# The order of TensorE around the expert sort: the sort's transpose ahead of the second shared down product, the first expert's products ahead of the last two

### What is the reference?

```python
h = rms_norm(x, norm_ffn_g[l]) * (1.0 + sc2) + sh2
x = x + g2 * moe_ffn(h, w_router[l], router_bias[l], ...)

def moe_ffn(h, ...):                         # t: 512 tokens x 1024
    scores = jax.nn.sigmoid(t @ w_router)    # 64 experts, top 4 of 8 groups, then top 8
    ...
    for e0 in range(0, N_EXPERTS, EXPERT_BLOCK):
        hg = jnp.einsum('nd,edf->nef', t, w_gate[sl])      # 1024 -> 256 for each expert
        hu = jnp.einsum('nd,edf->nef', t, w_up[sl])
        hw = jax.nn.silu(hg) * hu * combine[:, sl, None]
        routed = routed + jnp.einsum('nef,efd->nd', hw, w_down[sl])
    shared = (jax.nn.silu(t @ ws_gate) * (t @ ws_up)) @ ws_down
    return (routed + shared)
```

### What was edited?

On TensorE the transpose of `found` and the small product behind it move ahead of `shared_hT(1)` and `shared_down(1)`. `shared_gu` is cut into two halves, gate and up; for the fourth tile the transposes of expert 0's rows stand between them. Expert 0's gate and up products move ahead of `shared_down(2)`, and expert 1's row transposes ahead of `shared_hT(3)` and `shared_down(3)`. ScalarE and VectorE get the matching order: the casts and low parts of the first two experts move ahead of some of the shared expert's work. No instruction is added or left out.

```diff
@@ -837,13 +837,16 @@
             last.then_inc(rt_mm, 1)
 
 
+            def shared_half(t, m):
+                for c in range(C):
+                    last = pe.matmul(bank[4 + t % 2][:, m * FF:(m + 1) * FF], h2T[:, c, t * P:(t + 1) * P], (ws_g, ws_u)[m][:, c, :], start=(c == 0), stop=(c == C - 1))
+                return last
+
             def shared_gu(t):
                 if t >= 2:
                     pe.wait_ge(shw_ok, t - 1)
-                for m, w in enumerate((ws_g, ws_u)):
-                    for c in range(C):
-                        last = pe.matmul(bank[4 + t % 2][:, m * FF:(m + 1) * FF], h2T[:, c, t * P:(t + 1) * P], w[:, c, :], start=(c == 0), stop=(c == C - 1))
-                last.then_inc(sgu_mm, 1)
+                shared_half(t, 0)
+                shared_half(t, 1).then_inc(sgu_mm, 1)
 
             def shared_hT(t):
                 pe.wait_ge(shw_ok, t + 1)
@@ -936,24 +939,26 @@
             pe.wait_ge(wsd_ok, FC)
             shared_down(0)
             shared_gu(2)
-            shared_hT(1)
-            shared_down(1)
 
             pe.wait_ge(found_ok, 1)
             pe.transpose(bank[1][:, 0:P], found[:], ident[:]).then_inc(found_tr, 1)
             pe.wait_ge(foundT_ok, 1)
             pe.wait_ge(flip_set, 1)
             pe.matmul(bank[1][:, P:P + NE], flip[:], found_T[:, NE:2 * NE], start=True, stop=True).then_inc(flip_mm, 1)
-            shared_gu(3)
-            shared_hT(2)
-            shared_down(2)
+            shared_hT(1)
+            shared_down(1)
+            pe.wait_ge(shw_ok, 2)
+            shared_half(3, 0)
             pe.wait_ge(src_ok, 1)
             rows_T_of((None, 0))
+            shared_half(3, 1).then_inc(sgu_mm, 1)
+            shared_hT(2)
+            pe.wait_ge(sh_ok, 2)
+            gate_up_of((None, 0))
+            shared_down(2)
+            rows_T_of((None, 1))
             shared_hT(3)
             shared_down(3)
-            pe.wait_ge(sh_ok, 2)
-            gate_up_of((None, 0))
-            rows_T_of((None, 1))
             gate_up_of((None, 1))
             pe.wait_ge(lmat_ok, 1)
             pe.matmul(bank[6][:, 0:2 * MAXX], ones[0:MAXX, :], lmat[0:MAXX], start=True, stop=True).then_inc(list_mm, 1)
@@ -1285,14 +1290,14 @@
             shared_hT_copy(0)
             shared_silu(2)
             shared_hT_copy(1)
+            act.wait_ge(src_ok, 1)
+            rows_high_of((None, 0))
             shared_silu(3)
             shared_hT_copy(2)
-            act.wait_ge(src_ok, 1)
-            rows_high_of((None, 0))
+            gate_up_high_of(0, (None, 1))
+            rows_high_of((None, 1))
             shared_hT_copy(3)
             act.wait_ge(shw_ok, T)
-            gate_up_high_of(0, (None, 1))
-            rows_high_of((None, 1))
             gate_up_high_of(1, (None, 1))
             down_high_of((None, 0))
             silu(0, 0, 0)
@@ -1712,9 +1717,10 @@
             link(dve.scalar_tensor_tensor(later[:], found_T[:, 0:NE], 0.0, bank[1][:, P:P + NE], ALU.is_equal, ALU.mult))
             link(dve.tensor_tensor(later[:], later[:], found_T[:, 0:NE], ALU.add))
             dve.tensor_scalar(src_tab[:], later[:], -1.0, LAST, ALU.mult, ALU.add).then_inc(src_ok, 1)
+            gate_up_low_of(0, (None, 0))
             shared_out(1)
-            gate_up_low_of(0, (None, 0))
             gate_up_low_of(1, (None, 0))
+            rows_low_of((None, 0))
             shared_hidden(3)
 
             dve.wait_ge(pos_mm, 1)
@@ -1741,11 +1747,10 @@
                 last = dve.tensor_scalar(lmat[0:MAXX, s, :], ident[0:MAXX, 0:MAXX], lcol[0:MAXX, s:s + 1], None, ALU.mult)
             last.then_inc(lmat_ok, 1)
             dve.wait_ge(lmat_ok, 1)
+            gate_up_low_of(0, (None, 1))
             shared_out(2)
-            rows_low_of((None, 0))
+            rows_low_of((None, 1))
             shared_out(3)
-            gate_up_low_of(0, (None, 1))
-            rows_low_of((None, 1))
             gate_up_low_of(1, (None, 1))
             down_low(0, 0)
             dve.wait_ge(shT_tr, T)
```

### What did one profiled run look like?

How to read it: one execution, slowest core, us unless ns; L and a number is a source line. 1 busy time by engine, 2 the same in 40 slices (tenths; PEclk the granted TensorE clock), 3 DMA queues, 4 the chain that set the end, 5 groups by cost and what they waited for, 6 DMA issues and landing times.

```text
span 1029.9 us, 14081 instructions
## 1 busy us (share of the span) xinstructions
PE 943.8 (92%) x4259; PEld 718.0 (70%) x4260; DVE 832.5 (81%) x1288; ACT 596.4 (58%) x1050; POOL 262.3 (25%) x179
## 2 busy tenths in 40 slices
PE   1899999996998889999999999999999999899995
PEld 1654675675886668777878777778677777676774
DVE  4898767443559669999999999999898989898884
ACT  4215354675022157777777777777676757576661
POOL 1000000540002104243444342333333333232322
PEclk9999999998998999999999999999999999999997
DMA  9996200400157379999999999999999999999982
GB/s 349 397 381 246 82 0 21 164 1 11 41 194 302 114 293 386 373 382 361 357 373 377 370 352 353 357 348 343 365 350 325 329 357 347 350 365 348 360 261 32
DMA packets 93680, 286.26 MB, mean 278 GB/s; under 512 B 19496, under 2 KB 20008, under 8 KB 92752
## 3 DMA queue, kind: packets, MB, share of 16 engines
q1 hardware_dynamic: 71424, 248.04, 63.7%
q0 software_dynamic: 19056, 36.89, 13.9%
q10 hardware_dynamic: 3168, 0.94, 0.4%
HBM read 282.50 MB, written 37.88 MB: 311 GB/s over the span
## 4 chain that ended last, share of the span: by engine, by line
PE 32%; SPq 30%; DMA 24%; DVE 6%; issue 5%; ACT 3%; POOL 0%; POOLq 0%; DVEq 0%; ACTq 0%
SPq L466 20%; DMA out<-oute,src_tab 19%; SPq L471 10%; PE bank L649 6%; PE bank L610 4%; PE bank L612 4%; PE bank L611 4%; PE bank L705 3%; DMA w_gu<-in_w_exp_up 2%; PE bank L743 2%; PE bank L762 2%; PE bank L862 1%; DMA x_sb<-in_x 1%; PE bank L845 1%; PE bank L753 1%
## 5 line engine op out<-in xcount | busy, mean ns | idle before, releaser
L1642 DVE TENSOR_TENSOR gu_low<-w_gu,gu_high 128x1024 fp32r<-128x1024 f32 (+1 forms) x256 | 267.4, 1086 | 24.5 <-ACT gu_high L1234 21.8
L1234 ACT CAST gu_high<-w_gu 128x1024 fp32r<-128x1024 f32 (+1 forms) x256 | 229.9, 952 | 82.4 <-DMA w_gu<-in_w_exp_up 42.8
L566 POOL DMA_INDIRECT out<-oute,src_tab x64 | 127.2, 1988 | 417.8 <-DMA out<-oute,src_tab 309.9
L610 PE MATMUL bank<-gu_high,xeT_high 128*128 128x512 f32 x448 | 182.6, 408 | 7.2 <-DVE xeT_low L1642 7.1
L612 PE MATMUL bank<-gu_high,xeT_low 128*128 128x512 f32 x448 | 176.4, 394 | 0.0
L611 PE MATMUL bank<-gu_low,xeT_high 128*128 128x512 f32 x448 | 175.9, 393 | 0.0
L1642 DVE TENSOR_TENSOR d_low<-w_d,d_high 128x1024 fp32r<-128x1024 f32 x128 | 150.5, 1217 | 3.5 <-ACT d_high L1240 3.5
L1240 ACT CAST d_high<-w_d 128x1024 fp32r<-128x1024 f32 x128 | 128.1, 1049 | 39.5 <-DMA w_d<-in_w_exp_down 23.0
L610 PE MATMUL bank<-d_high,hwT_high 128*128 128x512 f32 x256 | 107.4, 420 | 5.9 <-DVE hwT_low L1642 5.6
L560 POOL DMA_INDIRECT xe<-h_rows,src_tab x64 | 96.1, 1502 | 51.0 <-DVE src_tab L1714 24.9
L610 PEld LDWEIGHTS bank<-gu_high,xeT_high 128*128 128x128 f32 x448 | 84.7, 189 | 26.3 <-issue 6.3
(11 more groups left out here) (297 smaller groups left out, 1344.0 us busy)
## 6 DMA issues: line engine op xcount, KB each, us to landing
w_gu<-in_w_exp_gate SPq DMA_DIRECT2D x128, 512.0 KB, 8.4
w_gu<-in_w_exp_up SPq DMA_DIRECT2D x128, 512.0 KB, 18.6
w_d<-in_w_exp_down SPq DMA_DIRECT2D x128, 512.0 KB, 11.5
ada_w<-in_w_ada SPq DMA_DIRECT2D x8, 2048.0 KB
first_w<-in_w_ada SPq DMA_DIRECT2D x3, 2048.0 KB, 23.2
w_out<-in_w_out SPq DMA_DIRECT2D x2, 2048.0 KB, 9.8
w_lat_sb<-in_w_in SPq DMA_DIRECT2D x1, 2688.0 KB, 23.2
x_sb<-in_x SPq DMA_DIRECT2D x1, 2048.0 KB, 14.0
```

Source lines behind the costliest of these rows:

```text
L566: pool.indirect_dma_start(out_rows, bass.IndirectOffsetOnAxis(ap=rows, axis=0), oute[i][:], None, bounds_check=last_row, oob_is_err=False, ...
L610: pe.matmul(dst, xh, wh, start=start, stop=False)
L1234: act.copy(gu_high[half][:, m, 0:SPLIT[half]], w_gu[half][i][:, m, 0:SPLIT[half]]).then_inc(gu_high_ok[half], 1)
L1642: return dve.tensor_tensor(low, whole, high.bitcast(F32), ALU.subtract)
```

### How fast was the old version?

| | before |
|---|---|
| median of 3 runs | 1029.61 us (1028.05 to 1035.42) |
| the profiled execution's own time | 1031.68 us |
| its span in the trace | 1029.9 us |
| TensorE matmuls busy | 943.8 us (92%) |
| VectorE busy | 832.5 us (81%) |
| ScalarE busy | 596.4 us (58%) |
| GpSimd busy | 262.3 us (25%) |
| HBM over the span | 311 GB/s |
| chain that ended last | PE 32%, DMA queue of SyncE 30%, DMA 24%, DVE 6% |

### Faster or slower?

| | before | after |
|---|---|---|
| median, 20 runs each | 1032.49 us (1027.14 to 1035.42) | 1036.34 us (1032.60 to 1040.01) |
| the profiled execution's own time | 1031.68 us | 1032.60 us |
| its span in the trace | 1029.9 us | 1030.8 us |
| TensorE matmuls busy | 943.8 us (92%) | 946.0 us (92%) |
| VectorE busy | 832.5 us (81%) | 830.9 us (81%) |

The account below looks back on a forecast made before the run. It took the handover order among TensorE, ScalarE and VectorE as the bound, then a chain of scatters with DMA engines full. 1029.6 + 0 (path) + 1 (late loads) = 1030.5 us as written, range 1024 to 1037 us.

Parts of the forecast that it names:

- The start of the loads: Expert 3's weight loads, issued once x is stored, at 368.69 us before: 7 us later, at about 376 us.
- the last addition to x: End of the shared expert's work: predicted near 372 us, where it ended at 364.72 us before.
- most of it to be caught up: 0 to 2 us: DMA engines, full from 372 to 400 us: time lost to expert 3's late loads mostly recovered, costing 0 to 2 us.
- the scatters: Behind the changed stretch: a chain of scatters, one after the other, 9.59 us each, sets the pace.
- The row table: Sort's transpose, taken from behind the second shared down product, could run about 4 us earlier; the table was ready at 346.31 us.
- expert 0's products: On TensorE, ahead of the last two shared down products: start some 9 us earlier, at about 354 us.
- the late loads unrecovered would give 1036 us: Slower case: expert 3's load delay is not caught up, giving 1036 us; no separate chance, slower by over 1% had 0.09.
- VectorE's list of work: From expert 1's low weights, at about 372.0 instead of 371.86 us, the list is unchanged: path gains about 0 us, within 1.5.
- the low part of the hidden rows: In VectorE's unchanged list, at 380.88 us before; releases expert 0's down product and later the scatters; about 0 us gained.

### Why was the prediction wrong?

The main cause: the change makes expert 3's weight loads start 5.3 us later, and the DMA engines, which are full from there on (mean share 1.01 up to 1000 us), never get that time back. The kernel was slower by a ratio of 1.0044 (1.0029 to 1.0059), about 4.5 us. Times of after are compared with those of before below with 1.97 us added, because its execution was ahead by so much before anything that was reordered.

**The start of the loads was foreseen.** The loads wait until the last tile of x is stored, since their buffers lie over x. The change puts the last two shared down products behind expert 0's products, so the last addition to x ends 5.4 us later and the loads begin 5.3 us later, where the prediction had about 7 us for both.

**The step that failed: "most of it to be caught up: 0 to 2 us".** Its reason was that these weights are needed only near 388 us. That much held: up to 568 us ScalarE, their first user, is not seen to wait for weights in after. But room at the first use does not bring lost transfer time back. A late start is caught up only where the transfers are faster than their users, and they are not. From 372 to 1000 us the windows of before and after (stretch, length, busy us of PE, PEld, DVE, ACT and POOL, granted clock, DMA share, GB/s) are

```profile
372.00:1000.00 628.00, 603.99 (x2775) 474.96 (x2775) 580.64 (x741) 449.34 (x739) 213.43 (x121) 1.00 1.01 356
```

```profile
372.00:1000.00 628.00, 602.61 (x2752) 471.27 (x2751) 574.80 (x736) 439.12 (x732) 211.12 (x122) 1.00 1.01 357
```

The DMA engines are full (share 1.01) and deliver the same 356 and 357 GB/s, whatever the engines do. VectorE's timeline has one line for the hidden rows of each expert. Those of experts 12, 21, 27 and 63 (counted from 0) in before are

```profile
491.09 0.48 DVE L1666 SCALAR_TENSOR_TENSOR hw<-bank,slots,sgate 128x256 f32<-128x256 f32 x1
...
577.44 0.48 DVE L1666 SCALAR_TENSOR_TENSOR hw<-bank,slots,sgate 128x256 f32<-128x256 f32 x1
...
636.96 0.48 DVE L1666 SCALAR_TENSOR_TENSOR hw<-bank,slots,sgate 128x256 f32<-128x256 f32 x1
...
1010.22 0.48 DVE L1666 SCALAR_TENSOR_TENSOR hw<-bank,slots,sgate 128x256 f32<-128x256 f32 x1 [1.01 <-ACT sgate L1259]
```

and in after

```profile
486.47 0.48 DVE L1671 SCALAR_TENSOR_TENSOR hw<-bank,slots,sgate 128x256 f32<-128x256 f32 x1
...
572.83 0.47 DVE L1671 SCALAR_TENSOR_TENSOR hw<-bank,slots,sgate 128x256 f32<-128x256 f32 x1
...
636.60 0.48 DVE L1671 SCALAR_TENSOR_TENSOR hw<-bank,slots,sgate 128x256 f32<-128x256 f32 x1
...
1011.03 0.48 DVE L1671 SCALAR_TENSOR_TENSOR hw<-bank,slots,sgate 128x256 f32<-128x256 f32 x1 [1.11 <-ACT sgate L1264]
```

From expert 12 to 21 both took 9.6 us for each expert; from 27 to 63 it took 10.4 us in both. Each expert needs six loads of 512 KB and at most 0.58 MB of gathers and scatters, 3.7 MB; at 9.6 us that would be an estimated 388 GB/s, more than the 356 that come. So the engines eat up the weights that were loaded ahead, until the loads set the pace. When the stock is gone is told by ScalarE's first wait for weights, in after and then in before:

```profile
569.22 2.00 ACT L1239 CAST gu_high<-w_gu 128x1024 fp32r<-128x1024 f32 x2 [1.00 <-DMA w_gu<-in_w_exp_up]
```

```profile
815.87 2.00 ACT L1234 CAST gu_high<-w_gu 128x1024 fp32r<-128x1024 f32 x2 [0.81 <-DMA w_gu<-in_w_exp_up]
```

With the 1.97 us added, after is 2.6 us ahead at expert 12 and still at 21, 1.6 us behind at 27, and 2.8 us behind at the end: it ran ahead on a stock that was smaller by the 5.3 us, and lost its lead within six experts when that was used up. (These are two single executions, and that of after is the shortest of its 20.) Before slows down too, from about 620 us, without a wait of ScalarE for weights until 816 us; what sets its pace in between was not settled.

**That the loads have fallen behind can be read from SyncE's queue long before the stock is gone.** The timeline of before, then of after, from 442 us on:

```profile
443.94 0.81 SPq L471 DMA_DIRECT2D w_d<-in_w_exp_down  x2
447.01 0.33 SPq L466 DMA_DIRECT2D w_gu<-in_w_exp_gate  x1
447.44 0.51 SPq L466 DMA_DIRECT2D w_gu<-in_w_exp_up  x1
```

```profile
439.15 4.67 SPq L466 DMA_DIRECT2D w_gu<-in_w_exp_gate  x1
443.91 1.01 SPq L466 DMA_DIRECT2D w_gu<-in_w_exp_up  x1
445.10 2.64 SPq L471 DMA_DIRECT2D w_d<-in_w_exp_down  x2
448.37 2.52 SPq L466 DMA_DIRECT2D w_gu<-in_w_exp_gate  x1
```

Before issues a load of 512 KB in 0.33 to 0.51 us, as soon as a buffer is free; after needs 1 to 4.7 us for such a load in these lines, since the queue is still behind. Summed over the rows from 400 to 450 us, issuing took 11.9 us in before and 42.8 us in after; in before it first reaches 47 us in the 50 us from 600 us. In the same way the chain that ended last goes through this queue from 411 us on in after, and from 636 us on in before; up to there it goes mostly through the scatters, which the prediction took as the pace of everything behind. The waits of the queue say the same: the loads of before waited for buffers that TensorE had still in use (102.4 us in 45 waits and 42.0 us in 24 between 340 and 1025 us), those of after hardly ever (the two rows give what was waited for, us in total, times and the longest):

```profile
SPq L343 <- PE bank L612: 8.0, 5, 2.4
SPq L343 <- PE bank L891: 3.9, 3, 1.9
```

ScalarE waited for gate and up weights 68.9 us instead of 37.0 and for down weights 59.0 us instead of 23.0. The Trainium skill, in DMA: Bandwidth & Descriptors, section Specifications, gives about 358 GB/s as the limit of HBM for one core. The means of 356 and 357 GB/s here lie close to it. But stretches of 4 us in before reached 415 GB/s, so no run here shows that this limit is what binds; what is shown is that the DMA engines were busy throughout (share 1.01).

**It is the loads, not the new order of the engines.** In the kernel before, with nothing changed but a wait that makes the loads 10.8 us late, the time rose by 9.0 us (ratio 1.0088, 1.0058 to 1.0119). In the changed kernel, with every compute engine in the new order and only 2 MB of expert 4's weights loaded ahead of expert 3's while the DMA engines were mostly idle (share 0.37 from 338 to 372 us in after), it fell to 0.9993 of before (0.9972 to 1.0013), while the same kernel without that swap, its loop on SyncE rearranged alike, stayed at 1.0033 (1.0014 to 1.0053). The two delays, 5.3 and 10.8 us, cost 4.5 and 9.0 us. With intervals of 3.0 to 6.1 and 6.0 to 12.3 us, and delays read from one trace each, whether the whole of a delay is paid or somewhat less stays open. With only the sort's transpose moved, loads start as in before and the ratio was 1.0019 (0.9990 to 1.0048): no harm shown, none excluded.

**What was right.** The row table came 4.4 us earlier (about 4 was said), and expert 0's products started 9.5 us earlier (some 9). The prediction also named the mechanism that held, as a rival: "the late loads unrecovered would give 1036 us". That this figure meets the measured 1036.34 us is in part luck, since it put a delay of about 7 us on a base of 1029.6 us, where the delay was 5.3 us and the base of 20 runs 1032.49 us.

**What was mis-sized.** VectorE's list of work was put at 0 us, within 1.5; it moved up by 1.7 us, and the low part of the hidden rows by 2.0 us, since the last addition to x ended at 370.1 us (with the 1.97 us added) and not at 372. That gain is real and stood at 2.6 us at expert 21, but it lies on engines that wait for weights later, and none of it is seen at the end. For the late loads the prediction allowed 0 to 2 us and put 1 us into its sum; they cost about 4.5 us, with the gain on the engines already in it.

### What carries over to other kernels?

Where the DMA engines are full from some point to the end and the users could go faster, the start of that stream is on the path that sets the end, and a microsecond there is worth nearly one at the end (5.3 us cost about 4.5 here, 10.8 us about 9), while an earlier start of the engines, 2.0 us here, was worth nothing. Before an order is changed, look for what releases the first load of the stream, here the store of x whose place the buffers take; whether a queue has slack is told by its issue slices and by whether it waits for buffers, not by the share alone. If the release must be late, put loads that need something else ahead of it in the queue, as 2 MB of expert 4's weights did here.

### What did the runs show of the hardware?

The issue slice of one and the same 512 KB load was 0.33 us in before and up to 4.67 us in after, near 440 us, when the transfers had fallen behind. The Trainium skill, in Perfetto Trace Analysis, section What "DMA-bound" means, reads an issuing track that is solid with DMA slices as the sequencer being the limit, by generating descriptors. Here the same load was issued in 0.33 us in before, so its length in after is not the work of issuing it; that it is back-pressure from loads still queued is inferred. The busy share of the DMA engines does not tell the two apart. The windows from 400 to 450 us of before and after end in a share of 1.04 both, though issuing took 11.9 and 42.8 us in them:

```profile
400.00:450.00 50.00, 48.70 (x230) 38.60 (x229) 47.33 (x61) 37.06 (x62) 17.15 (x10) 1.00 1.04 378
```

```profile
400.00:450.00 50.00, 49.59 (x233) 39.30 (x232) 48.37 (x62) 37.72 (x62) 18.36 (x10) 1.00 1.04 379
```

TensorE's clock fell for a short time in the trace of after and not in that of before. The windows of after, from 375 to 386 us, have the granted clock behind the five busy times:

```profile
375.00:378.00 3.00, 0.59 (x3) 0.54 (x4) 3.00 (x7) 1.61 (x6) 0.00 (x0) 1.00 0.92 294
378.00:382.00 4.00, 4.00 (x14) 3.15 (x12) 0.71 (x2) 0.00 (x0) 0.00 (x0) 0.58 1.04 412
382.00:386.00 4.00, 4.00 (x20) 3.29 (x20) 3.89 (x5) 3.20 (x4) 1.78 (x1) 1.00 1.01 407
```

Ahead of it TensorE had waited 2.4 us for VectorE; before waited 1.8 us at the same place and kept the full clock. That the longer wait made the difference is not shown: in the kernel before with only the loads made late, and in the one with only the sort's transpose moved, the wait was 1.8 us as well, and the clock fell, as their windows from 378 to 382 us show:

```profile
378.00:382.00 4.00, 2.32 (x6) 1.86 (x7) 2.99 (x8) 1.48 (x6) 0.00 (x0) 0.67 0.92 305
```

```profile
378.00:382.00 4.00, 2.16 (x7) 1.61 (x7) 3.36 (x8) 1.85 (x7) 0.00 (x0) 0.72 1.03 418
```

At the lower level, 1.2 GHz, a matmul came every 0.43 us instead of every 0.23; eight of them in after cost TensorE about 1.6 us. It did not set the time: with expert 4's loads put ahead, the kernel has the same granted clock from 372 to 400 us, 0.94, and took the time of before.
